# Grouping the score matmuls of two attention steps, and splitting the conv norm in two

### Which function is being tuned?

```python
h = modulate(rmsnorm(x, norm1_g), sh1, sc1)
x = x + 0.5 * g1 * swiglu(h, ffn1_w_gate, ffn1_w_up, ffn1_w_down)      # D_FF = 2816
h = modulate(rmsnorm(x, norm2_g), sh2, sc2)
x = x + g2 * hybrid_mixer(h, ...)     # 8 attention heads of 64, 8 conv groups of 64
h = modulate(rmsnorm(x, norm3_g), sh3, sc3)
x = x + 0.5 * g3 * swiglu(h, ffn2_w_gate, ffn2_w_up, ffn2_w_down)
return rmsnorm(x, final_g)

# hybrid_mixer
att = softmax(q k^T / 8 + F[t] - F[s], causal) v     # F = cumsum(log sigmoid(f))
cv = gate_b * short_conv(gate_c * xc, conv_w)
y = rmsnorm of each group of 64 of [att, cv], times group_norm_g
return y @ w_out
```

### What was edited?

- The scores of steps s+2 and s+3 are issued together, ahead of the FFN matmuls and the values of steps s and s+1. Before, the scores of step s+1 stood ahead of step s.
- The probability tiles are eight in place of six; the two new ones lie where the squares `sq[2]` and `sq[3]` are, so the conv norm uses two squares in turn.
- The conv norm of four channel groups is done in two halves (in block 0 the matmuls and scales stay together), and `gn_att` and `gn_conv` stand ahead of the scores of a pair. The order of the tanh on ScalarE is as it was.

```diff
+        o_osb = room(4096)
+        o_sq = room(4096)
         pt = [at(f"pt{k}", o_pt + 1024 * k, [128, TB], BF16) for k in range(6)]
+        pt += [at(f"pt{k}", o_sq + 2048 + 1024 * (k - 6), [128, TB], BF16) for k in range(6, 8)]
...
-                mm = e.matmul(ps[:], blk_b[:], sq[n][:], start=True, stop=True)
+                mm = e.matmul(ps[:], blk_b[:], sq[n % 2][:], start=True, stop=True)
...
                 qk(0)
+                qk(1)
                 for s in range(len(steps)):
-                    if s + 1 < len(steps):
-                        qk(s + 1)
+                    if s % 2 == 0:
+                        if s >= nkb and s % nkb == 2:
+                            gn_att(s // nkb - 1)
+                        if s == 4 or (s == 6 and i > 0):
+                            gn_conv(i, s - 4)
+                            gn_conv(i, s - 3)
+                            if i == 0:
+                                gn_conv(i, 2)
+                                gn_conv(i, 3)
+                        if s + 2 < len(steps):
+                            qk(s + 2)
+                            qk(s + 3)
                     fill(total * (2 * s + 1) // (2 * len(steps)), (i, s))
                     pv(s)
                     fill(total * (2 * s + 2) // (2 * len(steps)), (i, s))
-                    if s >= nkb and s % nkb == 2:
-                        gn_att(s // nkb - 1)
-                    if s == 3:
-                        for n in range(4):
-                            gn_conv(i, n)
...
-                e.activation(sq[n][:], gsrc[n][:], AF.Square).then_inc(a_gcs, 1)
-
-            def gc_rstd(i):
+                if n >= 2:
+                    act.wait_ge(pe_done, G.end[("gc", i, n - 2)])
+                e.activation(sq[n % 2][:], gsrc[n][:], AF.Square).then_inc(a_gcs, 1)
+
+            def gc_rstd(i, n0):
...
+                    if s == 2:
+                        gc_square(i, 0)
+                        gc_square(i, 1)
+                    if s == 5:
+                        gc_rstd(i, 0)
+                        gc_square(i, 2)
+                        gc_square(i, 3)
+                    if s == (5 if i == 0 else 7):
+                        gc_rstd(i, 2)
                     if s >= nkb and s % nkb == 1:
                         ga_square(i, s // nkb - 1)
                     if s >= nkb and s % nkb == 3:
                         gn_ln(i, s // nkb - 1)
-                    if s in (1, 2):
-                        gc_square(i, 2 * s - 2)
-                        gc_square(i, 2 * s - 1)
-                    if s == 4:
-                        gc_rstd(i)
                     if s > 0:
                         tanhs((i, s - 1))
```

More of the change, by code:

```diff
@@ L154, in build_program @@
         y1 = [at(f"y1{k}", o_pt + 2048 + 2048 * k, [128, TB], F32) for k in range(2)]
-        o_osb = room(4096)
         osb = [at(f"osb{k}", o_osb + 2048 * k, [128, TB], F32) for k in range(2)]
-        o_sq = room(4096)
         sq = [at(f"sq{k}", (o_sq if k < 4 else o_osb) + 1024 * (k % 4), [128, TB], BF16) for k in range(8)]
@@ L511, in pv @@
                         c0 = 2 * half
-                        mm = e.matmul(po[:, n0:TB], Vc[:, kb, pr, c0:c0 + 128], pt[(2 * s + half) % 6][:, n0:TB],
+                        mm = e.matmul(po[:, n0:TB], Vc[:, kb, pr, c0:c0 + 128], pt[(2 * s + half) % 8][:, n0:TB],
                                       start=(kb == 0), stop=(kb == nkb - 1))
@@ L700, in gc_rstd @@
                     act.wait_ge(v_fx, 8 * max(0, i - 1))
-                for n in range(4):
+                for n in range(n0, n0 + 2):
                     ps = group(("gc", i, n))
                     e.activation(gcr[n][:], ps[:], AF.Ln, bias=EPS, scale=1.0).then_inc(a_gcl, 1)
-                for n in range(4):
+                for n in range(n0, n0 + 2):
                     act.wait_ge(a_gcl, 4 * i + n + 1)
@@ L802, in attention @@
                         ps = group(("s", i, s, half))
-                        e.activation(pt[(2 * s + half) % 6][:, n0:TB], ps[:, n0:TB], AF.Exp, bias=biasT[:, kb, h:h + 1],
+                        e.activation(pt[(2 * s + half) % 8][:, n0:TB], ps[:, n0:TB], AF.Exp, bias=biasT[:, kb, h:h + 1],
                                      scale=0.125).then_inc(a_p, 1)
+                    if s == 2:
[7 more added lines that the diff above has]
+                        gc_rstd(i, 2)
                     if s >= nkb and s % nkb == 1:
@@ L1120, in attention @@
                     ffn2_part((i, s))
-                    if s == 5:
-                        for n in range(4):
-                            gc_scale(i, n)
+                    if s == 5 or (s == 7 and i > 0):
+                        gc_scale(i, s - 5)
+                        gc_scale(i, s - 4)
+                        if i == 0:
+                            gc_scale(i, 2)
+                            gc_scale(i, 3)
                     if s >= nkb and s % nkb == 3:
```

### Where does the old version spend its time?

One profiled execution on the slowest core, in us unless ns is written; L12 is line 12 of the kernel. 1 busy time (PEld: TensorE's weight loads), 2 busy tenths in 40 slices (PEclk: granted clock), 3 DMA queues, 4 the chain that ended last, 5 costly groups with the idle time before them and its releaser, 6 DMA issues.

```text
span 3228.7 us, 42840 instructions; the slowest of 8 cores (3196.4 to 3228.7 us)
## 1 busy us (share of the span) xinstructions
PE 2910.3 (90%) x13572; PEld 1254.0 (39%) x13840; DVE 1124.8 (35%) x1832; ACT 1524.9 (47%) x2529; POOL 67.5 (2%) x146
## 2 busy tenths in 40 slices
PE   0798988999999979899998999999999999989997
PEld 0343433444444434344333334334334333423343
DVE  1433443533323344334334334224323322521243
ACT  0220323224224354445544555674775677498631
POOL 1000000000000000000000000000000000000000
PEclk9899989999999989999998999999999999999998
DMA  9949786665463344235335235225324422612253
GB/s 205 216 111 204 150 191 149 162 170 113 100 162 84 108 144 131 92 118 177 104 110 171 85 99 189 77 87 190 93 84 126 142 79 63 195 61 68 75 174 111
DMA packets 124534, 417.22 MB, mean 129 GB/s; under 512 B 14688, under 2 KB 20832, under 8 KB 118752
## 3 DMA queue, kind: packets, MB, share of 16 engines
q1 hardware_dynamic: 97344, 306.43, 31.8%
q0 software_dynamic: 13152, 82.86, 13.1%
q10 hardware_dynamic: 13824, 25.17, 2.7%
HBM read 410.75 MB, written 72.37 MB: 150 GB/s over the span
## 4 chain that ended last, share of the span: by engine, by line
PE 80%; DMA 7%; ACT 6%; issue 4%; DVE 2%; ACTq 0%; SPq 0%; DVEq 0%; POOL 0%; POOLq 0%
PE pb L444 18%; PE pb L347 16%; PE pb L456 9%; PE pb L365 9%; PE pb L512 7%; PE pb L490 5%; PE pb L427 5%; PE pb L558 3%; PE pb L404 3%; DMA ada_late<-ada 3%; DMA ada_early<-ada 2%; ACT pt L803 2%; PE pb L392 2%; PE pb L334 2%; DMA hms<-hst 1%
## 5 line engine op out<-in xcount | busy, mean ns | idle before, releaser
L803 ACT ACTIVATE pt<-pb,biasT 128x512 bf16<-128x512 f32 (+3 forms) x1152 | 682.2, 649 | 290.5 <-PE pb L490 188.6
L444 PE MATMUL pb<-hF,wsl 128*128 128x512 bf16 x2737 | 758.9, 389 | 57.3 <-DVE sg L1074 46.3
L444 PEld LDWEIGHTS pb<-hF,wsl 128*128 128x128 bf16 x2816 | 249.4, 99 | 375.6 <-issue 167.9
L512 PE MATMUL pb<-pt,Vc 128*128 128x512 bf16 (+3 forms) x1135 | 336.6, 371 | 33.1 <-ACT pt L803 21.0
L669 ACT ACTIVATE sl<-pb 128x512 bf16<-128x512 f32 x176 | 104.6, 594 | 542.0 <-PE pb L347 519.0
L456 PE MATMUL pb<-actT,wsl 128*128 128x512 bf16 x1371 | 345.5, 380 | 2.2 <-issue 0.8
L347 PE MATMUL pb<-hT,W1g 128*128 128x512 bf16 x1378 | 336.9, 384 | 7.5 <-ACT hT L637 5.8
L1074 DVE SCALAR_TENSOR_TENSOR sg<-th,pb 128x512 bf16<-128x512 f32 x176 | 121.0, 688 | 613.1 <-ACT th L772 555.8
L347 PE MATMUL pb<-hT,W1u 128*128 128x512 bf16 x1381 | 332.8, 381 | 1.8 <-issue 0.2
L365 PE MATMUL pb<-actT,wd 128*128 128x512 bf16 x1381 | 311.5, 383 | 17.9 <-DVE actT L954 16.3
L954 DVE TENSOR_TENSOR actT<-pb,sl 128x512 bf16<-128x512 f32 x176 | 121.6, 691 | 430.6 <-PE pb L347 334.5
(11 more groups left out here) (126 smaller groups left out, 2118.8 us busy)
## 6 DMA issues: line engine op xcount, KB each, us to landing
wsl<-sin SPq DMA_DIRECT2D x88, 512.0 KB, 4.9
wsl<-s2g SPq DMA_DIRECT2D x88, 512.0 KB, 3.7
wsl<-s2u SPq DMA_DIRECT2D x88, 512.0 KB, 3.6
ada_late<-ada ACTq DMA_DIRECT2D x96, 256.0 KB, 7.5
wsl<-s2d SPq DMA_DIRECT2D x64, 384.0 KB, 3.0
wd<-s1d SPq DMA_DIRECT2D x56, 384.0 KB, 21.8
wsl<-s2d SPq DMA_DIRECT2D x64, 320.0 KB, 2.9
wd<-s1d SPq DMA_DIRECT2D x56, 320.0 KB, 6.0
```

Of the source, the lines that this page charges most:

```text
L444: mm = e.matmul(ps[:], wv[:, kc, (fc % 2) * 128:(fc % 2 + 1) * 128], hF[:, kc, :], start=(kc == 0), stop=(kc == 7))
L512: mm = e.matmul(po[:, n0:TB], Vc[:, kb, pr, c0:c0 + 128], pt[(2 * s + half) % 6][:, n0:TB], start=(kb == 0), stop=(kb == nkb - 1))
L803: e.activation(pt[(2 * s + half) % 6][:, n0:TB], ps[:, n0:TB], AF.Exp, bias=biasT[:, kb, h:h + 1], scale=0.125).then_inc(a_p, 1)
```

### How long did it take before?

| | |
|---|---|
| time, median of 3 runs | 3218.18 us (3211.78 to 3220.37) |
| profiled execution | 3230.28 us, span 3228.7 us on the slowest core |
| spans of the 8 cores | 3196.4 to 3228.7 us |
| PE (TensorE matmul) busy | 2910.3 us, 90% |
| ACT (ScalarE) busy | 1524.9 us, 47% |
| DVE (VectorE) busy | 1124.8 us, 35% |
| chain that ended last | PE 80%, DMA 7%, ACT 6%, issue 4% |

### What was predicted before the run?

The prediction took TensorE to set the pace in the attention blocks, its matmuls about 0.22 us apart. It summed 3218 - 47 + 95 = 3266 us and predicted 3262 us, range 3200 to 3310, slower with chance 0.75.

### Faster or slower?

New time over old: 1.0455, so slower.

The changed kernel takes 3355.48 us (median, 3352.79 to 3388.42) against 3219.27 us: ratio 1.0455, 95% interval 1.0372 to 1.0537. In some executions of any kernel here the cores of one die ran at a lower granted clock and took longer (one of the kernel before, 3535.45 us, stands in its median); every ratio in this document leaves these out. It is slower, as forecast, but by 136 us where 44 were forecast, and outside the range. In the profiled execution (3352.79 us, span 3351.2 us) the eight attention stretches, from the first score of a block to its output projection, add up to 1589.8 us against 1453.5 before. That is 136 us more, 98 of them in blocks 5 to 7. The two profiled executions differ by 122.5 us, so the rest of the kernel, mostly the stretch ahead of the first score, took 14 us less. The means of the eight cores say the same: 1584.4 us of attention against 1450.0.

The account below looks back on a forecast made before the run.

Parts of the forecast that it names:

- the sum of what is added: Time added in the attention blocks by refilling all four score banks at one place: 95 us of stalls.
- The saving: TensorE in attention: one change between full and half-height matmuls and back saved per pair of steps, 224 x 0.21 = 47 us.
- 0.1 us ahead of the scores: On TensorE, the entry before the two scores was said to cost about 0.1 us more than a 0.22 us slot.
- its row at 2725.72: Timeline row before the change: an FFN gate's last matmul starts there, tanh at 2726.25, and the exponentials end at 2728.00.
- The stalls behind gates: Tanh waiting for FFN gates holds back exponentials the scores need: some 75 gates each in odd and even steps, 74 + 47 us.
- The discount and the norms: Stalls of 74 + 47 us taken as 95 for overlap with existing ones; conv norm's halves, each awaiting a logarithm, counted zero.
- The clock: TensorE's granted clock in attention: the prediction gave it no term.
- The strongest way to the other side: ScalarE catches up in the longer pairs, stalls under 10 us, switches saved give 3180 us; chance of faster overall 0.19.

### Why the change made the kernel slower, and the prediction too small

The main cause is the order of work on ScalarE against the new order on TensorE. The grouped scores of two steps refill all four score banks at one place, and need all four exponentials of the pair before. Between those exponentials ScalarE runs the tanh of an FFN gate (a group of FFN 2's matmuls), and it waits there for the gate's last matmul, which TensorE now issues behind the four scores. Scores that waited 0.4 us in all for exponentials waited 145.6 us, and ScalarE's wait for gates grew from 60 to 348 us. Moving only the tanh of odd steps (the second step of a pair) behind both exponentials brought the ratio to the kernel before from 1.0455 to 1.0128; running the tanh of both steps together brought it to 1.0080 (1.0003 to 1.0157). Undoing the grouping and keeping the rest gave 1.0006 (0.9928 to 1.0085).

The step of the prediction that failed is the sum of what is added: 95 us of stalls, with nothing for the norms and nothing for the clock. The runs show 119 us of waits and, as an estimate, 46 us of clock in its place. Point by point:

- **The saving: right.** The prediction put a change between half-height scores (64 of 128 rows) and full matmuls at 0.21 us, 47 us for 224 pairs. The trace after shows four scores in 0.54 us where two took 0.32, and the same over all places that no wait disturbs: two further scores cost 0.22 us, the usual distance from one matmul to the next, or one slot. The prediction's 0.1 us ahead of the scores cannot be read from its row at 2725.72 alone: two weight loads stand at 2725.51 and one matmul, so a record is missing, and two slots and 0.1 us lie up to the score at 2726.25. The Trainium skill, in "TensorEngine Tiling (Array Packing)", section Key Properties, says that changing the tiling mode drains TensorE; the trace agrees, with 0.1 us on each side of the scores.
- **The stalls behind gates: right in kind, right in sum by luck.** Forecast were 74 us for gates that close in odd steps and 47 in even ones; 96 and 26 us are in the trace, 122 against 121, because one error cancels the other. The odd ones were too small for a reason that the prediction did not have: 54 of them took 0.96 us each, as forecast (0.99 in the mean), but in 23 the tanh had to load its table behind a norm's logarithm, and these took 1.92 us each. Of the even ones, priced at 0.63 us in the mean over some 75, only 38 held up scores, 0.68 us each.
- **The discount and the norms: wrong by their difference.** The prediction lowered the stalls to 95 us because they overlap waits that were there before. Those did fall, by 66 us (FFN matmuls waiting for a gate's product 46 to 11, values 31 to 0), more than the 26 allowed. But the prediction also counted zero for the norms, and their waits rose from 20 to 62 us, since each norm now stands right ahead of scores that need its bank, behind a 1.28 us table load. The halves of the conv norm, for which the zero was meant, did cost nothing (ratio 1.0006 with the halves and without the grouping). Other waits for exponentials took 24 us more. All waits together rose by 119 us, not 95.
- **The clock: left out of the sum.** Waits were priced as time lost once. In blocks 5 to 7 the granted clock, 0.98 to 0.99 before, fell to between 0.92 and 0.95, some 46 us over all blocks, an estimate. With the tanh of both steps run together the mean of the eight cores was 0.96, 0.97 and 0.96, where it was 0.95, 0.93 and 0.93 with the change and 0.99 before: part of this loss went with the stalls. That the stalls cause it is argued from this; no run shows it alone.
- **The strongest way to the other side: not there.** It was that ScalarE catches up in the longer pairs and the stalls stay under 10 us. ScalarE has the time (busy 45%), but it spends it waiting for gates, 250.6 us ahead of the tanh and 97.7 us more ahead of its table load.

So the mechanism and the direction were right; the terms mis-sized were the norms' waits (42 us for zero) and the clock (46 us for zero). The terms together make +118 of the 136 us, and what the other 18 are stays open. Even with the tanh moved, the grouping does not pay: with the norms' logarithm replaced by a function without a table load, the grouped kernel and the kernel before both ran at 0.973 of the time before (3134.19 and 3136.84 us). There the grouped one still has some 30 us more of waits for exponentials and norms, which is most of the 47 us that it saves.

### What carries over to other kernels?

When one engine's work is grouped, write out the program order of the engine that feeds it: an instruction there that waits for something produced late in the group holds back everything behind it, however idle that engine is by its busy share. Move that instruction behind the work the group needs, or do not refill all buffers at one place. Look what else borrows the grouped buffers, and which functions with another table run between; ask of every stall of TensorE whether it loses clock besides.

### What did the runs show of the hardware?

- Where scattered waits of about 1 us, 3.0 at most, came into a stretch, the granted clock of the stretch was lower: in block 6 the mean of the eight cores went from 0.99 to 0.93, and was 0.97 when most of the waits for exponentials were gone.
- Replacing 64 logarithms of the norms by a function of the table in use took the table loads from 104 to 50 and gave some 85 us on the kernel before (ratio 0.9735, 0.9596 to 0.9874), although its waits for the norms are only 20 us. FFN matmuls that wait for a tanh waited less, too (46 to 24 us), so did values for exponentials (21 to 11 us), and length times (1 - clock) fell from 52 to 27 us.
- The Trainium skill, in "ScalarE: Activation LUTs", section What ACT_TABLE_LOAD costs, gives about 1283 ns for the load and about 1380 ns more for a drain, 2.66 us per switch. The trace agrees on the load (1.28 us); the drain shows neither ahead of it nor behind it: the exponentials from 2357.47 end at 2359.87, the load begins at 2359.89, and the logarithm starts at 2361.18, 0.01 us after the load has ended.
